# Products that nobody reads, in TensorE's waits of the layer norms

### What is the reference?

```python
def trunk_layer(x, mod, p, ctx):
    shift, scale, gate = mod[:, :, :, 0], mod[:, :, :, 1], mod[:, :, :, 2]
    h = modulate(x, shift[:, :, 0], scale[:, :, 0])
    x = layer_norm(ALPHA * x + 0.5 * gate[:, :, 0] * swiglu(h, ...), ...)
    h = modulate(x, shift[:, :, 1], scale[:, :, 1])
    u, state = token_mixing(h, p, ctx)          # begins with h @ w_in
    x = layer_norm(ALPHA * x + gate[:, :, 1] * u, ...)
    h = modulate(x, shift[:, :, 2], scale[:, :, 2])
    x = layer_norm(ALPHA * x + 0.5 * gate[:, :, 2] * swiglu(h, ...), ...)
    return x, state
```

### Which lines change?

A function `keep_busy(n)` issues n products of the ones matrix with 512 columns of a constant, into bank 0 of PSUM, which nobody reads there. It is called in every norm that has modulation pieces (three in layer 0, two in layer 1): three products between the rows of the second piece and its transpose, and after the transpose two in the norm ahead of the mixers, five in the others.

```diff
+                def keep_busy(n):
+
+                    for _ in range(n):
+                        mm(banks[:, 0, :], ones, cc("masks")[:, 0:512], start=True, stop=True)
+
                 def layer_norm(sub):
                     mods = norm_mods(l, sub)
                     rows_bank = 1 if sub == 1 else 2
...
                     over_features(4, SQS, "var_ready")
                     if mods:
                         mod_piece(*mods[1], rows_bank)
+                        keep_busy(3)
                         mod_turn(*mods[1], 3)
+                        keep_busy(2 if sub == 0 else 5)
```

### What does the profiler show before the change?

One profiled execution on the slowest core, in us unless ns is written; L12 is line 12 of the kernel. 1 busy time (PEld: TensorE's weight loads), 2 busy tenths in 40 slices (PEclk: granted clock), 3 DMA queues, 4 the chain that ended last, 5 costly groups with the idle time before them and its releaser, 6 DMA issues.

```text
span 3050.1 us, 46450 instructions
## 1 busy us (share of the span) xinstructions
PE 2916.8 (96%) x20109; PEld 2591.8 (85%) x20109; DVE 1285.9 (42%) x1850; ACT 896.4 (29%) x1254; POOL 32.3 (1%) x32
## 2 busy tenths in 40 slices
PE   6999999998999899999989999999999998999997
PEld 6999999676755699999989999977776657999997
DVE  3223225445764622322452322364366645233236
ACT  3222222323353422222242222233234514222223
POOL 0000000000000000000000000001000000000000
PEclk9999999999999999999999999999999999999998
DMA  8323334103220322322532232331141113213321
GB/s 295 87 62 84 83 110 138 49 21 101 80 90 14 111 70 64 85 78 72 171 113 77 67 83 78 116 109 55 28 137 57 64 28 111 69 58 88 83 57 54
DMA packets 359737, 259.02 MB, mean 85 GB/s; under 512 B 27232, under 2 KB 310180, under 8 KB 359460
## 3 DMA queue, kind: packets, MB, share of 16 engines
q1 hardware_dynamic: 359588, 256.85, 27.9%
HBM read 253.25 MB, written 3.57 MB: 84 GB/s over the span
## 4 chain that ended last, share of the span: by engine, by line
PE 90%; DVE 5%; ACT 1%; issue 1%; DMA 1%; SPq 1%; DVEq 0%; ACTq 0%
PE banks L751 57%; PE banks L661 17%; PE banks L608 1%; PE banks L1226 1%; PE banks L1052 1%; PE banks L880 1%; PE banks L1264 1%; PE banks L1247 1%; DMA w_slots<-in_ffn_w_gu 1%; PE banks L1219 1%; DVE x_res L1896 1%; DVE w_split L1758 1%; PE banks L946 1%; PE banks L931 1%; DVE x_res L1920 1%
## 5 line engine op out<-in xcount | busy, mean ns | idle before, releaser
L751 PE MATMUL banks<-h_hi,w_split 128*128 128x320 f32 x5312 | 1170.8, 309 | 2.1 <-DVE mod L1706 2.1
L751 PEld LDWEIGHTS banks<-h_hi,w_split 128*128 128x128 f32 x5312 | 888.7, 188 | 2.9 <-issue 2.9
L751 PE MATMUL banks<-h_lo,w_split 128*128 128x320 f32 x2656 | 820.7, 309 | 0.0
L751 PE MATMUL banks<-hid_hi,w_split 128*128 128x320 f32 x2816 | 624.0, 309 | 0.1
L1758 DVE TENSOR_TENSOR w_split<-w_slots,w_split 128x2048 fp32r<-128x2048 f32 x152 | 348.4, 2292 | 431.0 <-ACT w_split L1311 431.0
L1311 ACT ACTIVATE arena<-banks 128x640 f32<-128x640 f32 (+8 forms) x336 | 171.0, 537 | 1200.6 <-PE banks L751 886.5
L751 PEld LDWEIGHTS banks<-h_lo,w_split 128*128 128x128 f32 x2656 | 498.5, 188 | 0.0
L751 PEld LDWEIGHTS banks<-hid_hi,w_split 128*128 128x128 f32 x2816 | 471.7, 188 | 1.7 <-issue 1.2
L751 PE MATMUL banks<-hid_lo,w_split 128*128 128x320 f32 x1408 | 435.1, 309 | 0.0
L1311 ACT ACTIVATE w_split<-w_slots 128x2048 fp32r<-128x2048 f32 x152 | 290.2, 1909 | 413.2 <-PE banks L751 397.0
L1840 DVE TENSOR_TENSOR arena<-arena,banks 128x640 f32<-128x640 f32 x88 | 72.2, 821 | 748.5 <-ACT arena L1311 748.4
(11 more groups left out here) (265 smaller groups left out, 2386.1 us busy)
## 6 DMA issues: line engine op xcount, KB each, us to landing
w_slots<-in_ffn_w_gu SPq DMA_DIRECT2D x176, 512.0 KB, 5.2
arena<-in_w_mod SPq DMA_DIRECT2D x14, 2048.0 KB, 12.0
w_slots<-in_ffn_w_down SPq DMA_DIRECT2D x64, 384.0 KB, 3.6
w_slots<-in_ffn_w_down SPq DMA_DIRECT2D x64, 320.0 KB, 4.3
h_mod<-in_w_mod SPq DMA_DIRECT2D x8, 2048.0 KB, 8.0
w_slots<-in_w_mod SPq DMA_DIRECT2D x8, 2048.0 KB, 9.1
mixed<-in_w_mod SPq DMA_DIRECT2D x6, 2048.0 KB, 8.9
w_slots<-in_w_in SPq DMA_DIRECT2D x6, 2048.0 KB, 7.8
```

The lines of the kernel that those rows point to most:

```text
L751: ins = mm(banks[:, b0 + hf, 0:HALF], w[:, k, :], x[:, k, t], start=w is wlo and k == 0, stop=w is whi and x is hi and k == kt - 1, skip_g ...
```

### How long did it take before?

| what | value |
|---|---|
| time, median of 3 | 3052.41 us (3051.79 to 3053.1) |
| the profiled execution's own time | 3052.09 us |
| its span | 3050.1 us |
| PE busy | 2916.8 us, 96% |
| DVE busy | 1285.9 us, 42% |
| ACT busy | 896.4 us, 29% |
| mean granted TensorE clock | 0.983 of full |
| chain that ended last, by engine | PE 90%, DVE 5%, ACT 1% |

### Faster or slower?

Run time stayed within half a per cent, down by 0.26%.

The changed kernel takes 3043.57 us (median of 11, 3041.61 to 3045.43), the kernel before 3051.63 us in the same comparison (median of 11, 3050.37 to 3053.1). The ratio is 0.9974, with a 95% interval of 0.9965 to 0.9982: 5.5 to 10.7 us of 3052. The predicted time was 3047.2 us, the range 3044.8 to 3050.0. The 0.26% of the ratio is the case "faster by over 0.2%", which was given 15%; the interval reaches from 0.18% to 0.35%.

The account below looks back on a forecast made before the run. The prediction took TensorE, busy for 96% of the span, to bound the kernel. It added 4.4 us for two projections and 0.8 us for the third norm, 5.2 us in all, giving 3047.2 us, range 3044.8 to 3050.0.

Parts of the forecast that it names:

- faster by over 0.2%: Whole kernel: the outcome of a time more than 0.2% below the kernel before, given 15%; within 0.2% was given 79%.
- the size of the two projections: Projection behind norm 0, one per layer: at 2.4 GHz it loses about 2.1 to 2.3 us, 4.4 us for both.
- the products fit: Waits of the norms: added products of 2.7, 1.8 and 4.5 us fit waits of 3.65, 2.33 and 5.4, delaying nothing.
- The feared case: All norms: clock falls anyway, products take 1.8 us each and end late, time near 3065 us; slower by over 0.2% given 6%.
- no gain in norm 1: Second norm, both layers: TensorE has caught up by 1061.16, where it waits 0.91 us for a low half; gain zero.
- norm 2: Third norm: four tiles after the fifth low half end at 1559.5 instead of 1560.28, a gain of 0.8 us.
- the later work shifts with it: Work behind the gains: a chain of TensorE that moves earlier by the summed 5.2 us.

### Why was the prediction right in its mechanism and 3 us short in its sum?

**The cause.** Norm 0 is the norm ahead of the mixers, and the projection is the first product behind it. Long products in the two waits of norm 0 keep TensorE at 2.4 GHz, and the projection takes 17.46 us in both layers instead of 19.68 and 19.78 us, at a granted clock of 1.00 instead of 0.89 in layer 0. The whole change takes the kernel from 3051.6 to 3043.6 us. With the products in norm 0 alone it took 3042.5 us; with the same number of products four columns wide 3050.6 us, whose ratio to the kernel before, 0.9997, has an interval that holds 1. The shorter projections are 4.5 of the 8.1 us; the rest is accounted for only in part, as told below. The Trainium skill, in "TensorE: Matmul & The Clock Gate", section "What's actually happening", has the lower clock as the default state, which activity releases. The trace agrees that it takes activity to come back: behind a wait of 6.32 us in the opening of the kernel before, TensorE works without a gap from 34.31 us on and stays at the slow pace, 0.27 us from one record to the next instead of 0.15, until 40.05 us. The kernel itself doesn't begin at the lower level: the granted clock is 1.00 in its first 20 us.

**Right: the size of the two projections.** The prediction read eight weight loads 0.53 us apart where 0.27 was due and gave 2.2 us for each layer, 4.4 us. Measured: 2.22 and 2.31 us.

**Right: the products fit.** Three, two and five products were to end inside waits of 3.65, 2.33 and 5.4 us. They take 2.84, 1.88 and 4.46 us, and TensorE still waits 0.87, 0.60 and 1.18 us behind them. The feared case, products at 1.2 GHz that end late, did not occur. Its price of 13 us left out the three products ahead of the transpose, which at 1.8 us each would have been 5.4 us in a wait of 3.65, five times.

**Right: no gain in norm 1. Too large, and not shown to be the change's: norm 2.** Norms 1 and 2 are the norms ahead of the FFNs, whose first products are paced by VectorE, which makes each tile's low half. Behind norm 1 they now start at 2.4 GHz and wait 0.6 to 0.9 us at three tiles; from the end part of the mixers' output projection to the FFN's second gate product it is 59.58 us against 59.63. Behind norm 2 of layer 0 the prediction gave 0.8 us; from the norm's sum to the second gate product it is 30.01 us against 30.48, 0.5 us. Part of the miss is that the last four of the eight tiles take 7.30 us behind the fifth low half (1555.72 - 1548.42), where the sum had four times 12 products of 0.147 us, 7.06. Nor do the 0.5 us need the long products: without them in norm 2 the stage took 30.05 and 30.06 us in two traces and 30.48 to 30.54 in three. With the products in these two norms alone the kernel took 3050.0 us, ratio 0.9995 (0.9986 to 1.0004).

**Wrong: "the later work shifts with it".** This step put every stage but the projections and norm 2 at no change, so that the sum ended at 5.2 us. Measured were 8.1 us between the medians, and 5.2 lies just outside the interval of 5.5 to 10.7. Stages that the change does not touch did not keep their length. The first pair of traces is 8.3 us apart: 4.5 us are the projections, 0.5 norm 2, 0.6 a weight transfer ahead of it, 0.3 the mixers of both layers, 1.2 the opening and 1.1 the end behind the last FFN's products. In a second trace of the changed kernel, of an execution of 3045.46 us, the span is 6.4 us shorter than before: 4.5, 0.5, 0.6, 0.1, 0.6 and 0.0 for the same stages.

Where a clock that falls or comes back at another moment does this, the traces show it. In the opening TensorE came back to 2.4 GHz at 40.05 us before and at 37.9 us after, and at half the pace those 2.1 us cost about 1.0 of the 1.2 us, by estimate. The same section of the Trainium skill says that the same kernel starts with a different number of slow products from run to run; the trace agrees in the opening, whose code is the same: behind that wait 21 records are slow before and 13 after, and over all eight traces the opening took 80.5 to 81.9 us. In the mixers, some 448 us of work behind the projection, the clock sometimes falls at short waits and sometimes not. With the products in layer 1 alone, a stretch of that layer's mixers took 79.3 us at a granted clock of 1.00 in its first 80 us, against 82.8 us and 0.94 before. But that is the largest case. The mixers took 446.1 to 448.3 us in the seven layers where the projection's clock was kept (mean 447.7), and 447.9 to 449.4 in the nine where it wasn't (mean 448.4): the groups overlap, and the changed kernel's own two traces have 448.0 to 448.3.

**Still open: why the medians save more than the projections each time.** Single executions of the changed kernel spread over 3.8 us (3041.61 to 3045.43), but the excess came back: 8.1 and 8.2 us in two sets of runs, 9.1 us with norm 0 alone filled in both layers, all against 4.5 us of projections, and with norm 0 of layer 1 alone 5.0 us between the medians (3.4 by the ratio, interval 0.6 to 6.1) against 2.3. No stage gives it in every trace. The opening was 80.5 to 81.2 us in the three traces with norm 0 filled in both layers and 81.5 to 81.9 in the other five, yet it lies ahead of every added product, and no run shows a link. The weight transfer was off the chain in both traces of the changed kernel and in the one with four columns, which saved next to nothing, and on it in the other five. The end behind the last FFN's products was as long as before in the second trace, and short in the one with four columns. What is shown of the excess is that the clock comes and goes at different moments in stages of the same code; why that favours the kernels with norm 0 filled is not. The range was too narrow for it.

### What carries over to other kernels?

Before filling an idle wait to keep TensorE's clock, look at what paces the first work behind it: here the work fed by finished data (the projection) gained 2.2 us in layer 0 and 2.3 us in layer 1, and the work paced by VectorE's tiles gained nothing that could be told at twice the clock. Filling one of several short waits in a row may not do: with three long products in the first of two and none in the second, most of the loss stayed (19.16 us, where 19.68 was the time without any and 17.46 with both waits filled). And where the clock falls elsewhere in the kernel differs from execution to execution, so a sum by rows needs a margin of some microseconds on a kernel that has such dips: the same opening took 80.5 to 81.9 us, the same mixers 446.1 to 449.4.

### What was not expected of the hardware?

- The clock can fall while TensorE is busy again: with three long products in the wait ahead of the transpose, none behind it and 2.32 us of idle there, the projection began at full pace and slowed after about 1.4 us (its weight loads 0.53 us apart from 538.74 to 541.41).
- Matmuls of four columns, each with its full weight load, did not keep the clock: six records took 0.83 us, the transpose behind them took 0.47 us (0.33 with the long products), and the projection 19.09 us (17.46 with the long ones).
- The clock can fall in sparse stretches without a long wait, and need not: one stretch of the mixers, in which TensorE never waits for more than 2.3 us, took 82.76 us with a granted clock of 0.94 in its first 80 us in one trace, and 79.33 us at 1.00 in another, for the same code.
